# A decoder trunk on eight cores: the first FFN's output product goes from three split passes to plain fp32

## The chip, the cores and the metric

The kernel runs on one Trainium2 chip, on its 8 cores, as one program with different inputs per core; the cores do not talk to each other. The metric is the device time of the slowest core in microseconds (us), in fp32 throughout. TensorE's tracks are called PE (matmuls) and PEld (weight loads) here, VectorE is DVE, ScalarE is ACT, GpSimd is POOL, and SP is the engine whose queue issues the weight loads from HBM. L1225 means line 1225 of the kernel.

## The reference

Two layers on a sequence of 512 tokens with 1024 features. Each has a mixer and then a gated FFN; the change touches the FFN of layer 0 alone.

```python
D_MODEL = 1024; SEQ = 512; DEPTH = 2
FFN_HIDDEN = 2816
def swiglu_ffn(h, w_in, w_out):
    g, u = jnp.split(h @ w_in, 2, axis=-1)
    return (jax.nn.silu(g) * u) @ w_out

def reference(x, ...):
    for i in range(DEPTH):
        h = rms_norm(x, mixer_norm_w[i])
        if i % 2 == 0:
            x = x + forgetting_attention(h, attn_w_in[0], attn_b_f[0], attn_w_out[0])
        else:
            x = x + spatial_gating_mixer(h, sgu_w_in[0], sgu_ln_g[0], ...)
        x = x + swiglu_ffn(rms_norm(x, ffn_norm_w[i]), ffn_w_in[i], ffn_w_out[i])
    return rms_norm(x, final_norm_w)
```

## The kernel before

**Who computes what.** A core owns 64 tokens of the output. For attention and the first FFN it works on the 128 tokens of its chunk, from the spatial mixer's `su` part on only on its own 64.

**Items.** All large weights are cut into 106 items of 1 MB (128 partitions x 2048 fp32 numbers), read once each by every core. They are numbered in the order in which PE uses them: `v` 0 to 3, `q` 4 to 7, `k` 8 to 11, `ao` (attention's output) 12 to 15, `in0` 16 to 37 (first FFN, input), `out0` 38 to 48 (first FFN, output), `sv` 49 to 56, `su` 57 to 64, `so` 65 to 72 (spatial mixer), `in1` 73 to 94, `out1` 95 to 105 (second FFN). The last two come in four pieces each. After each item's last matmul PE increments the semaphore `items_used` (`used`).

**Rooms.** An item lies in one of 11 raw slots or in one of 8 "rooms", stretches of SBUF that are free for part of the program (`high1`, `high2`, `high3`, `own`, `queries`, `values0`, `inputs0`, `inputs1`). The table `ROOM` gives each room's first and last item number for which it may serve; `plan_loads` hands every item, in the order of loading, the place that comes free first. SP issues the loads in that order, each behind a wait on `items_used` for the item that lay there before (`BEFORE`). With all places but the two `inputs` rooms in use there are 17, so a load then waits until PE is done with the item 17 before it. Before the change `inputs0` serves item 23 alone and `inputs1` item 29 alone.

**Split and plain products.** fp32r, a reduced form of fp32, is multiplied in one pass but carries fewer bits. A split item is therefore cut in two: ACT copies the raw item as fp32r (`hi`, L570), DVE subtracts that from the raw item (`lo`, L865) and writes the rest over the raw one; the features are cut in the same way, and PE multiplies high by low, high by high and low by high (`product`, L1225 to L1227), three matmuls for one. ACT's copies take four high buffers in turn: `HI_AFTER` says which item must be used before one is written. A plain item (the list `PLAIN`) is left as it landed, and PE multiplies fp32 by fp32 with one matmul instruction (L1418 for two `ao` items; L1534 and L1545 for everything from `su` on); the trace shows each of these as two rows. From `su` on the stationary side is only 64 tokens wide, and two such products stand side by side in the array's columns.

**The first FFN.** For j = 0 to 10 PE multiplies items 16+2j and 17+2j into 256 gate and 256 value columns; ACT takes silu (`sg`, L742), DVE multiplies (`a_tok`, L1097), PE transposes the result one round later (`turn_hidden`, L1490), and ACT and DVE write it twice into `aT`, high (`hidden_high`, L729) and rest (`hidden_low`, L1086). Then the 11 `out0` items are each multiplied with two 128-row slices of `aT` into banks 6 and 7 (`deep`, `deep_part`): 12 matmuls of 128x512 per item. After them come the residual (`x1`, L1063), the transposes of the new tokens (L1471), and the split of the features for `sv` (L714, L1071).

**The end.** After item 105 come the fold of the two halves (`fold_out`, L1611), the last norm and the store.

Of the kernel before, what the change touches and what calls it, by code (L numbers as in the profile page):

```python
# [23 lines left out]
F32 = mybir.dt.float32  # L24
# [6 lines left out]
P = 128  # L31
# [40 lines left out]
PIECED = [0, 1, N_ITEMS - 2, N_ITEMS - 1]  # L72

WHOLE = FIRST["su"]
PLAIN = [FIRST["ao"], FIRST["ao"] + 2, *range(WHOLE, N_ITEMS)]
HALVED = [*range(FIRST["k"], FIRST["ao"])]
SPLIT_AT = []
_split = 0
# [42 lines left out]
for _n in (FIRST["ao"] + 1, FIRST["ao"] + 3, FIRST["in0"], FIRST["in0"] + 1):  # L121
# [4 lines left out]

ROOM = {"high1": (5, N_ITEMS), "high2": (6, N_ITEMS), "high3": (FIRST["k"] - 1, N_ITEMS), "own": (FIRST["k"] - 1, N_ITEMS),
        "queries": (9.5, N_ITEMS), "values0": (9.7, N_ITEMS), "inputs0": (FIRST["ao"] - 1, 23),
        "inputs1": (FIRST["ao"] - 1, 31)}

LOADS = [*range(23), *range(24, 29), 23, *range(29, N_ITEMS)]

# [23 lines left out]
def build_program(nc):  # L156
# [20 lines left out]
    with ctx:  # L177
# [25 lines left out]
        for i in range(1, HI_SLOTS):  # L203
# [54 lines left out]

        top[0] = base  # L260
        aT = place("aT", [P, KF, 2, P], F32R)
        aT2 = at("aT2", [P, KF, OWN], F32, base)

        shift_rows = at("shift_rows", [G + 1, P], F32, base)

        assert ROOM["inputs0"][1] == FIRST["in0"] + 7 and ROOM["inputs1"][1] < FIRST["in0"] + 2 * CHUNKS
        room_at["inputs0"] = base + 3 * (KF // CHUNKS) * 8 * P
        room_at["inputs1"] = room_at["inputs0"] + 4 * ITEM
        assert room_at["inputs1"] + 4 * ITEM <= top[0]

        v = at("v", [P, GW], F32, room_at["inputs1"])
        assert base + 4 * KF * OWN <= room_at["inputs0"]
        sum_rows = at("sum_rows", [G + 1, G * OWN], F32, room_at["inputs0"])
        y2 = at("y2", [P, D], F32, room_at["inputs0"])
        wsT = at("wsT", [P, G, OWN], F32, room_at["inputs0"] + 4 * G * OWN)
        high2 = place("high2", [P, ITEM], F32R)
        xT = place("xT", [P, KD, OWN])
        assert top[0] <= values_at
# [66 lines left out]
        half_out = sem("half_out")  # L346
        x1_done, x1_sq, x1_turned = sem("x1_done"), sem("x1_sq"), sem("x1_turned")
        hh_done, hl_done, xT_copied = sem("hh_done"), sem("hl_done"), sem("xT_copied")
        silu_done, a_done, a_turned, ah_done, al_done = (sem(n) for n in ("silu_done", "a_done", "a_turned", "ah_done",
                                                                          "al_done"))  # L350
        vg_done, stats_done, vc_done, mix_scaled = (sem(n) for n in (
            "vg_done", "stats_done", "vc_done", "mix_scaled"))
        tiles_marked, rstd_ready, vc_pool = sem("tiles_marked"), sem("rstd_ready"), sem("vc_pool")
# [200 lines left out]
        def _(act):  # L554
# [169 lines left out]
            tokens_squared(0)  # L724
            hi(19)

            def hidden_high(j):
                act.wait_ge(a_turned, j + 1)
                nc.scalar.activation(aT[:, 2 * j:2 * j + 2, 0, :], quad(bank[j % 2])[:, 0:2, :], ACT.Copy)\  # L729
                    .then_inc(ah_done, 1)  # L730

            for j in range(CHUNKS):
                n = FIRST["in0"] + 2 * j
                if j == 0:
                    act.wait_ge(r_done, 2)
                else:
                    hi(n + 4)
                    hidden_high(j - 1)
                act.wait_ge(items_used, n + 2)

                ge(act, a_done, j - 1)
                nc.scalar.activation(sg[:, j % 2, :], bank[4 + j % 2][:, 0:HALFB], ACT.Silu, scale=r_col[:, 0:1])\  # L742
                    .then_inc(silu_done, 1)
                if j == 0:
                    hi(n + 4)
                hi(n + 5)
            for i in range(CHUNKS - 1):
                hi(FIRST["out0"] + i + 4)
                if i == 0:
                    hidden_high(CHUNKS - 1)  # L750

            features_high(1, N_SGU)
# [90 lines left out]
        def _(dve):  # L844
# [236 lines left out]
            scale_from(2, 1, r_col[:, 0:1])  # L1081
            lo(19)

            def hidden_low(j):
                dve.wait_ge(ah_done, j + 1)
                nc.vector.tensor_tensor(aT[:, 2 * j:2 * j + 2, 1, :], quad(bank[j % 2])[:, 0:2, :],  # L1086
                                        aT[:, 2 * j:2 * j + 2, 0, :].bitcast(F32), ALU.subtract).then_inc(al_done, 1)

            for j in range(CHUNKS):
                n = FIRST["in0"] + 2 * j  # L1090
                if j >= 1:
                    lo(n + 4)
                    hidden_low(j - 1)
                dve.wait_ge(silu_done, j + 1)

                ge(dve, a_turned, j - 1)
                nc.vector.scalar_tensor_tensor(out=a_tok[:, j % 2, :], in0=bank[4 + j % 2][:, HALFB:BLK],  # L1097
                                               scalar=r_col[:, 0:1], in1=sg[:, j % 2, :], op0=ALU.mult,
                                               op1=ALU.mult).then_inc(a_done, 1)
                if j == 0:  # L1100
                    lo(n + 4)
                lo(n + 5)
            for i in range(CHUNKS - 2):
                lo(FIRST["out0"] + i + 4)
                if i == 0:
                    hidden_low(CHUNKS - 1)

            residual(1, 6, FIRST["sv"])
# [100 lines left out]
        def _(pe):  # L1210
# [274 lines left out]
            def turn_hidden(j):  # L1485
                pe.wait_ge(a_done, j + 1)

                ge(pe, al_done, j - 1)
                for e in range(2):
                    ins = nc.tensor.transpose(quad(bank[j % 2])[:, e, :], a_tok[:, j % 2, e * P:(e + 1) * P], ident[:, :])  # L1490
                ins.then_inc(a_turned, 1)
# [9 lines left out]
                if j >= 1:  # L1501
                    turn_hidden(j - 1)
            for i in range(CHUNKS):
                pe.wait_ge(al_done, i + 1)
                deep(FIRST["out0"] + i, 6, lambda k: (aT[:, k, 0, :], aT[:, k, 1, :]), 2 * i, i == 0, i == CHUNKS - 1)
                if i == 0:
                    turn_hidden(CHUNKS - 1)

# [227 lines left out]
```

## Time and profile before

| | us |
|---|---|
| runs of the kernel | 410.01, 410.55 and 424.06, median 410.55 |
| profiled execution: span of the slowest core (3) | 411.1 |
| spans of the eight cores in it | 406.3 to 411.1 |
| PE busy on core 3 | 390.2 of 411.1 |
| DVE, ACT, POOL busy | 223.2, 215.7, 43.2 |
| HBM read by the core | 115.75 MB |

The profile gives one time, the span from the first to the last instruction; the execution that it shows has no other time of its own. It stands 0.55 us above the median, so nothing measurable lies around the span, and a change of the slowest core's span is read as the same change of the median. The third run, 424.06, was disturbed and is not what the sums refer to.

### The profile page before, as it was taken

What the parts mean: (1) busy time and instruction counts of PE and PEld (TensorE: products, weight loads), DVE (VectorE), ACT (ScalarE), POOL (GpSimd) and SP (SyncE); (2) the same over time, 40 slices, a digit from 0 to 9 for tenths busy, and PEclk for the clock granted to TensorE, in tenths of its full rate; (3) what the DMA queues carried; (4) which work ended last, traced back from release to release, by engine and by line L of the source; (5) the groups of instructions that cost most, each with busy time, mean ns of one, the idle gap of its engine ahead of it and who ended that gap; (6) DMA issues with size and microseconds to landing.
All of it is one profiled execution on the core that took longest, in us unless ns stands there. A gap on an engine that the chain in (4) does not pass through costs nothing.

```text
span 411.1 us, 4936 instructions; the slowest of 8 cores (406.3 to 411.1 us)
## 1 busy us (share of the span) xinstructions
PE 390.2 (95%) x1918; PEld 265.1 (64%) x1918; DVE 223.2 (54%) x273; ACT 215.7 (52%) x282; POOL 43.2 (11%) x42
## 2 busy tenths in 40 slices
PE   8989999989999998999999999999999899999973
PEld 7768878868787655788888888774543444444222
DVE  2895746746554449899998887796200210000004
ACT  5944436565666667988777866883120331212102
POOL 2442000311121100000000000125240000000000
PEclk9999999999999999999999999999999999999998
DMA  8999999992445699999999999999999999999960
GB/s 199 331 311 328 322 329 259 320 344 65 143 128 128 165 297 285 254 322 302 309 298 324 337 333 329 328 326 326 348 327 335 330 341 331 327 341 332 319 221 26
DMA packets 19801, 116.31 MB, mean 283 GB/s; under 512 B 2610, under 2 KB 3011, under 8 KB 6724
## 3 DMA queue, kind: packets, MB, share of 16 engines
q1 hardware_dynamic: 19040, 114.89, 87.6%
q10 hardware_dynamic: 740, 1.12, 0.9%
q8 instruction: 15, 0.25, 0.2%
q14 instruction: 6, 0.05, 0.0%
HBM read 115.75 MB, written 0.26 MB: 282 GB/s over the span
## 4 chain that ended last, share of the span: by engine, by line
PE 69%; DVE 11%; DMA 10%; ACT 5%; issue 2%; SPq 1%; ACTq 0%; DVEq 0%
PE bank L1225 14%; PE bank L1227 14%; PE bank L1226 14%; PE bank L1534 10%; DMA raw_high<-w_out 8%; PE bank L1545 5%; PE bank L1555 3%; DVE wl_high L865 3%; DVE wl L865 2%; DMA raw<-w_pieces 2%; DVE xl L904 2%; ACT high L570 2%; PE bank L1365 2%; PE bank L1356 1%; PE bank L1611 1%
## 5 line engine op out<-in xcount | busy, mean ns | idle before, releaser
L865 DVE TENSOR_TENSOR wl<-raw,high 128x2048 fp32r<-128x2048 f32 x19 | 43.3, 2288 | 5.3 <-ACT high L570 5.2
L570 ACT ACTIVATE high<-raw 128x2048 fp32r<-128x2048 f32 x19 | 36.6, 1925 | 4.9 <-PE bank L1227 4.9
L1227 PE MATMUL bank<-high,hT 128*128 128x512 f32 x92 | 36.2, 394 | 0.0
L1226 PE MATMUL bank<-high,hT 128*128 128x512 f32 x92 | 36.2, 393 | 0.0
L1534 PE MATMUL bank<-raw,h_own 128*64 128x512 f32 x152 | 35.5, 599 | 0.0
L865 DVE TENSOR_TENSOR wl<-raw,wh 128x2048 fp32r<-128x2048 f32 x13 | 29.6, 2288 | 4.8 <-ACT wh L570 4.8
L1164 DVE TENSOR_TENSOR xT<-xT,bank 128x256 f32<-128x256 f32 x4 | 1.7, 421 | 50.5 <-PE bank L1611 50.5
L1178 DVE TENSOR_TENSOR aT<-bank,sg 128x128 f32<-128x128 f32 x11 | 3.2, 291 | 46.7 <-ACT sg L827 46.7
L1225 PE MATMUL bank<-wl,hT 128*128 128x512 f32 x68 | 27.7, 407 | 0.6 <-DVE wl L865 0.6
L1225 PE MATMUL bank<-xl,kh 128*128 128x512 f32 x64 | 26.4, 413 | 1.5 <-DVE wl L871 1.5
L570 ACT ACTIVATE wh<-raw 128x2048 fp32r<-128x2048 f32 x13 | 24.8, 1913 | 4.9 <-PE bank L1227 2.6
L1226 PE MATMUL bank<-xh,kh 128*128 128x512 f32 x64 | 25.3, 395 | 0.0
L1227 PE MATMUL bank<-xh,wl 128*128 128x512 f32 x64 | 25.2, 394 | 0.0
L1555 PEld LDWEIGHTS bank<-fold_r,y 128*128 128x128 f32 x120 | 14.5, 191 | 12.2 <-issue 12.2
L1534 PEld LDWEIGHTS bank<-raw,h_own 128*64 128x64 f32 x152 | 10.0, 136 | 18.1 <-issue 17.6
L791 ACT ACTIVATE y<-bank 128x512 f32<-128x512 f32 x15 | 9.0, 597 | 23.4 <-PE bank L1534 23.4
L1225 PE MATMUL bank<-wl,xh 128*128 128x512 f32 x48 | 19.3, 402 | 1.9 <-DVE wl L853 1.9
L865 DVE TENSOR_TENSOR wl_high<-raw_high,high 128x2048 fp32r<-128x2048 f32 x7 | 17.6, 2520 | 4.6 <-ACT high L570 4.6
L1227 PEld LDWEIGHTS bank<-high,hT 128*128 128x128 f32 x92 | 17.3, 188 | 4.2
L1226 PEld LDWEIGHTS bank<-high,hT 128*128 128x128 f32 x92 | 17.3, 188 | 3.4
L1227 PE MATMUL bank<-wh,xl 128*128 128x512 f32 x48 | 19.0, 396 | 0.0
L1226 PE MATMUL bank<-wh,xh 128*128 128x512 f32 x48 | 19.0, 395 | 0.0
(270 smaller groups left out, 834.9 us busy)
## 6 DMA issues: line engine op xcount, KB each, us to landing
raw<-w_in SPq DMA_DIRECT2D x26, 1024.0 KB, 17.3
raw<-w_out SPq DMA_DIRECT2D x13, 1024.0 KB, 8.8
raw_high<-w_in SPq DMA_DIRECT2D x9, 1024.0 KB, 15.6
raw<-w_so SPq DMA_DIRECT2D x6, 1024.0 KB, 16.0
raw<-w_sv SPq DMA_DIRECT2D x5, 1024.0 KB, 10.1
raw<-w_su SPq DMA_DIRECT2D x5, 1024.0 KB, 12.6
raw<-w_q SPq DMA_DIRECT2D x4, 1024.0 KB, 22.3
raw<-w_k SPq DMA_DIRECT2D x4, 1024.0 KB, 28.3
```

The lines of the kernel that those rows point to most:

```text
L570: nc.scalar.activation(hi_of(n), raw_of(n), ACT.Copy).then_inc(w_hi, 1)
L791: nc.scalar.activation(y[:, b, :], bank[4 + b][:, :], ACT.Copy).then_inc(y_copied, 1)
L865: nc.vector.tensor_tensor(lo_of(n), raw_of(n), hi_of(n).bitcast(F32), ALU.subtract).then_inc(w_lo, 1)
L904: nc.vector.scalar_tensor_tensor(out=xl[:, k, :], in0=x_in[:, k, :], scalar=nw[:, N_ATT, k:k + 1], in1=xh[:, k, :].bitcast(F32), op0=ALU.m ...
L1225: nc.tensor.matmul(out_, a[0], b[1], start=start, stop=False)
L1226: nc.tensor.matmul(out_, a[0], b[0], start=False, stop=False)
L1227: return nc.tensor.matmul(out_, a[1], b[0], start=False, stop=stop)
L1356: ins = nc.tensor.transpose(quad(bank[4 + h % 2])[:, j, :], E[:, h % 2, j * P:(j + 1) * P], ident[:, :])
L1365: ins = nc.tensor.matmul(quad(bank[6 + p // 4])[MINE[a], p % 4, :], V[:, h // 8, j, h % 8 * HD:(h % 8 + 1) * HD], ET[:, a, j * P:(j + 1) * ...
L1534: ins = nc.tensor.matmul(bank[b][side(kk % 2), :], h_own[:, kk, :], piece(raw_of(n), k), start=kk < 2, stop=kk >= KD - 2)
L1545: ins = nc.tensor.matmul(bank[6 + b][side(k), :], lhs(k), piece(raw_of(n), 2 * k + b), start=first, stop=last)
L1555: ins = nc.tensor.matmul(octo(bank[b])[:, i, :], y[:, b, i * P:(i + 1) * P], fold_r[:, r, :], start=True, stop=True)
```

## The change

The `out0` items join `PLAIN`: ACT and DVE no longer split them, and PE multiplies each with four plain matmuls instead of twelve split ones. `aT` is kept once, as fp32: ACT's copy stays, DVE's `hidden_low` goes, and what waited for it waits for ACT's copy (`aT_done`). The loop over an item is now by output half first, then by slice. `aT` takes half the room; the assignment of addresses keeps the later tensors where they were, and `inputs1`, which lay under the second part of the old `aT`, may now serve items up to 48.

```diff
-PLAIN = [FIRST["ao"], FIRST["ao"] + 2, *range(WHOLE, N_ITEMS)]
+PLAIN = [FIRST["ao"], FIRST["ao"] + 2, *range(FIRST["out0"], FIRST["sv"]), *range(WHOLE, N_ITEMS)]
...
-        "inputs1": (FIRST["ao"] - 1, 31)}
+        "inputs1": (FIRST["ao"] - 1, FIRST["sv"] - 1)}
...
-        aT = place("aT", [P, KF, 2, P], F32R)
+        aT = place("aT", [P, KF, P])
+        top[0] += 4 * KF * P
...
-        room_at["inputs0"] = base + 3 * (KF // CHUNKS) * 8 * P
-        room_at["inputs1"] = room_at["inputs0"] + 4 * ITEM
+        room_at["inputs0"] = base + 3 * (KF // CHUNKS) * 4 * P
+        late = base + 3 * (KF // CHUNKS) * 8 * P
+        room_at["inputs1"] = late + 4 * ITEM
...
-            def hidden_high(j):
+            def hidden_copy(j):
                 act.wait_ge(a_turned, j + 1)
-                nc.scalar.activation(aT[:, 2 * j:2 * j + 2, 0, :], quad(bank[j % 2])[:, 0:2, :], ACT.Copy)\
-                    .then_inc(ah_done, 1)
+                nc.scalar.activation(aT[:, 2 * j:2 * j + 2, :], quad(bank[j % 2])[:, 0:2, :], ACT.Copy)\
+                    .then_inc(aT_done, 1)
...
-            def hidden_low(j):
-                dve.wait_ge(ah_done, j + 1)
-                nc.vector.tensor_tensor(aT[:, 2 * j:2 * j + 2, 1, :], quad(bank[j % 2])[:, 0:2, :],
-                                        aT[:, 2 * j:2 * j + 2, 0, :].bitcast(F32), ALU.subtract).then_inc(al_done, 1)
...
             for i in range(CHUNKS):
-                pe.wait_ge(al_done, i + 1)
-                deep(FIRST["out0"] + i, 6, lambda k: (aT[:, k, 0, :], aT[:, k, 1, :]), 2 * i, i == 0, i == CHUNKS - 1)
+                n = FIRST["out0"] + i
+                pe.wait_ge(aT_done, i + 1)
+                landed(n)
+                for b in range(2):
+                    for k in range(2):
+                        ins = nc.tensor.matmul(bank[6 + b][:, :], aT[:, 2 * i + k, :], piece(raw_of(n), 2 * k + b),
+                                               start=i + k == 0, stop=i + k == CHUNKS)
+                    if i == CHUNKS - 1 and b == 0:
+                        ins.then_inc(half_out, 1)
+                used(ins)
```

How the instructions move. **PE**, at the start of `out0` in the kernel before: the end of item 38, the last transposes of `a_tok`, and the beginning of item 39 (`wl` is an item's low part, `high_103` and `wh` high buffers).

```order
L1225 MATMUL bank<-wl,aT 128x512
L1226 MATMUL bank<-high_103,aT 128x512
L1227 MATMUL bank<-high_103,aT 128x512
L1490 MATMUL bank<-ident,a_tok 128x128 x2
L1225 MATMUL bank<-wl_high_137,aT 128x512
L1226 MATMUL bank<-wh,aT 128x512
L1227 MATMUL bank<-wh,aT 128x512
```

The same place and the rest of `out0` in the changed kernel; L1483 are the transposes, L1464 the first work after `out0`.

```order
L1483 MATMUL bank<-ident,a_tok 128x128 x2
L1502 MATMUL bank<-raw,aT 128x512 x4
L1483 MATMUL bank<-ident,a_tok 128x128 x2
L1502 MATMUL bank<-raw_high_129,aT 128x512 x4
L1502 MATMUL bank<-raw_own,aT 128x512 x4
L1502 MATMUL bank<-raw,aT 128x512 x12
L1502 MATMUL bank<-raw_queries,aT 128x512 x4
L1502 MATMUL bank<-raw_values_131,aT 128x512 x4
L1502 MATMUL bank<-raw,aT 128x512 x4
L1502 MATMUL bank<-raw_inputs_133,aT 128x512 x4
L1502 MATMUL bank<-raw,aT 128x512 x4
L1464 MATMUL bank<-ident,x_109 128x128 x8
```

Twelve matmuls of an item have become four, nothing else stands between them, and one of the items now lies in `inputs1`.

**DVE**, from the last chunks of the first FFN to the residual, before (each L865 splits one item):

```order
L1097 SCALAR_TENSOR_TENSOR a_tok_116<-bank4,r_col_67,sg_115 128x256
L865 TENSOR_TENSOR wl_50<-raw_49,high1_108 128x2048
L865 TENSOR_TENSOR wl_50<-raw_49,high2_103 128x2048
L1086 TENSOR_TENSOR aT_96<-bank0,aT_96 128x2x128
L865 TENSOR_TENSOR wl_50<-raw_49,wh_51 128x2048
L865 TENSOR_TENSOR wl_queries_142<-raw_queries_134,high3_110 128x2048
L865 TENSOR_TENSOR wl_values0_139<-raw_values0_131,high1_108 128x2048
```

and in the changed kernel, down to the residual and the split after it:

```order
L1092 SCALAR_TENSOR_TENSOR a_tok_116<-bank5,r_col_67,sg_115 128x256
L1092 SCALAR_TENSOR_TENSOR a_tok_116<-bank4,r_col_67,sg_115 128x256
L866 TENSOR_TENSOR wl_50<-raw_49,high1_108 128x2048
L866 TENSOR_TENSOR wl_50<-raw_49,high2_103 128x2048
L1064 TENSOR_TENSOR x1_109<-x1_109,bank6 128x512
L1064 TENSOR_TENSOR x1_109<-x1_109,bank7 128x512
```

The splits of items 38 to 48 are gone; those of 49 and 50 still stand before the residual, and that of 51 behind the features, as before.

**SP**, the loads from the end of `out0` to `sv`, before:

```order
L444 DMA raw_values0_131<-w_out0 128x2048
L444 DMA raw_49<-w_out0 128x2048 x3
L444 DMA raw_49<-w_sv 128x2048 x3
L444 DMA raw_high1_127<-w_sv 128x2048
L444 DMA raw_49<-w_sv 128x2048
```

and now:

```order
L445 DMA raw_values0_131<-w_out0 128x2048
L445 DMA raw_49<-w_out0 128x2048
L445 DMA raw_inputs1_133<-w_out0 128x2048
L445 DMA raw_49<-w_out0 128x2048
L445 DMA raw_49<-w_sv 128x2048 x4
L445 DMA raw_high1_127<-w_sv 128x2048
```

Item 47 goes into `inputs1` when item 29 is used, where it waited for item 30. Items 47 to 64 so wait for the item 18 before them instead of 17; `inputs1` may not serve beyond item 48, and from item 65 on every load waits for the same item as before.

## Rows read from the trace of the kernel before

**Rows 1.** The page, part 2: 40 slices of the span.

```profile
DMA  8999999992445699999999999999999999999960
GB/s 199 331 311 328 322 329 259 320 344 65 143 128 128 165 297 285 254 322 302 309 298 324 337 333 329 328 326 326 348 327 335 330 341 331 327 341 332 319 221 26
```

**Rows 2.** Chain that ended last, core 3, its end (start, length).

```profile
361.55 33.72 DMA raw_high<-w_out
...
395.41 6.64 PE bank L1545 x24
```

**Rows 3.** Waits of PE in 376:405, core 3 (total, times, longest).

```profile
PE bank L1545 <- DMA raw<-w_out: 2.1, 2, 1.4
PE bank L1545 <- DMA raw_high<-w_out: 1.0, 1, 1.0
```

**Rows 4.** PE in time order, core 3: first out1 item, the fold.

```profile
376.72 1.89 PE L1545 MATMUL bank<-raw_queries,aT 128*64 128x512 f32 x8
...
401.98 2.00 PE L1611 MATMUL bank<-fold,y 128*128 128x64 f32 x16
```

**Rows 5.** The same of core 4, with the last item before the fold.

```profile
377.71 1.89 PE L1545 MATMUL bank<-raw_queries,aT 128*64 128x512 f32 x8
...
396.06 2.63 PE L1545 MATMUL bank<-raw_high,aT 128*64 128x512 f32 x8
398.63 2.00 PE L1611 MATMUL bank<-fold,y 128*128 128x64 f32 x16
```

**Rows 6.** The same of core 0: first out1 item, start of the fold.

```profile
378.52 1.89 PE L1545 MATMUL bank<-raw_queries,aT 128*64 128x512 f32 x8
...
399.44 2.00 PE L1611 MATMUL bank<-fold,y 128*128 128x64 f32 x16
```

**Rows 7.** Cores: span and mean granted TensorE clock.

```profile
core 0: 408.7 us, clock 0.984
...
core 3: 411.1 us, clock 0.996
core 4: 407.6 us, clock 0.991
```

**Rows 8.** PE in time order, core 3: out0, first matmul to what follows.

```profile
225.56 0.47 PE L1225 MATMUL bank<-wl,aT 128*128 128x512 f32 x1
...
228.42 0.38 PE L1490 MATMUL bank<-ident,a_tok 128*128 128x128 f32 x2
...
256.44 0.60 PE L1471 MATMUL bank<-ident,x 128*128 128x128 f32 x4
```

**Rows 9.** PE in order of time, core 3: a whole plain item, number 14.

```profile
152.04 3.59 PE L1418 MATMUL bank<-raw,oN 128*128 128x512 f32 x8
```

**Rows 10.** Instructions of tile raw: ns (min/median/max), first and last start.

```profile
L1418 PE MATMUL bank<-raw,oN x16: 590/592/697, 139.3 to 155.0; 128*128 128x512 f32 x16
```

**Rows 11.** Windows, core 3: PE, PEld, DVE, ACT, POOL busy, clock, DMA, GB/s.

```profile
225.60:256.60 31.00, 31.00 (x138) 25.12 (x137) 26.07 (x15) 22.06 (x14) 0.00 (x0) 1.00 1.00 335
256.60:283.20 26.60, 24.55 (x109) 18.77 (x108) 21.34 (x25) 17.76 (x26) 8.13 (x5) 1.00 0.99 328
164.50:213.00 48.50, 48.19 (x216) 38.80 (x215) 45.09 (x37) 40.57 (x36) 0.00 (x0) 1.00 0.98 297
```

**Rows 12.** The three longest waits of PE in 225:376, core 3.

```profile
PE bank L1534 <- DVE h_own L898: 1.2, 1, 1.2
PE bank L1225 <- DVE wl_high L865: 1.1, 2, 0.8
PE bank L1225 <- DVE wl L865: 0.6, 1, 0.6
```

**Rows 13.** DMA issues of two windows (105:125, 250:285): us to landing.

```profile
raw_queries<-w_in SPq DMA_DIRECT2D x1, 1024.0 KB, 6.0
...
raw<-w_so SPq DMA_DIRECT2D x6, 1024.0 KB, 16.0
```

**Rows 14.** One window of core 0, 326:331, same columns as rows 11.

```profile
326.00:331.00 5.00, 4.21 (x12) 1.38 (x14) 2.17 (x6) 1.90 (x3) 0.00 (x0) 0.66 0.99 342
```

More of the change, by code:

```diff
@@ L260, in build_program @@
         top[0] = base
-        aT = place("aT", [P, KF, 2, P], F32R)
+        aT = place("aT", [P, KF, P])
+        top[0] += 4 * KF * P
         aT2 = at("aT2", [P, KF, OWN], F32, base)
         shift_rows = at("shift_rows", [G + 1, P], F32, base)
-        assert ROOM["inputs0"][1] == FIRST["in0"] + 7 and ROOM["inputs1"][1] < FIRST["in0"] + 2 * CHUNKS
-        room_at["inputs0"] = base + 3 * (KF // CHUNKS) * 8 * P
-        room_at["inputs1"] = room_at["inputs0"] + 4 * ITEM
+        assert ROOM["inputs0"][1] == FIRST["in0"] + 7 and ROOM["inputs1"][1] < FIRST["sv"]
+        room_at["inputs0"] = base + 3 * (KF // CHUNKS) * 4 * P
+        late = base + 3 * (KF // CHUNKS) * 8 * P
+        room_at["inputs1"] = late + 4 * ITEM
         assert room_at["inputs1"] + 4 * ITEM <= top[0]
         v = at("v", [P, GW], F32, room_at["inputs1"])
[L273 to L276, printed above, removed]
+        assert base + 4 * KF * OWN <= late
+        sum_rows = at("sum_rows", [G + 1, G * OWN], F32, late)
+        y2 = at("y2", [P, D], F32, late)
+        wsT = at("wsT", [P, G, OWN], F32, late + 4 * G * OWN)
         high2 = place("high2", [P, ITEM], F32R)
@@ L348, in build_program @@
         hh_done, hl_done, xT_copied = sem("hh_done"), sem("hl_done"), sem("xT_copied")
-        silu_done, a_done, a_turned, ah_done, al_done = (sem(n) for n in ("silu_done", "a_done", "a_turned", "ah_done",
-                                                                          "al_done"))
+        silu_done, a_done, a_turned, aT_done = (sem(n) for n in ("silu_done", "a_done", "a_turned", "aT_done"))
         vg_done, stats_done, vc_done, mix_scaled = (sem(n) for n in (
@@ L737, in _ @@
                     hi(n + 4)
-                    hidden_high(j - 1)
+                    hidden_copy(j - 1)
                 act.wait_ge(items_used, n + 2)
@@ L749, in _ @@
                 if i == 0:
-                    hidden_high(CHUNKS - 1)
+                    hidden_copy(CHUNKS - 1)
             features_high(1, N_SGU)
@@ L1092, in _ @@
                     lo(n + 4)
-                    hidden_low(j - 1)
                 dve.wait_ge(silu_done, j + 1)
@@ L1104, in _ @@
                 lo(FIRST["out0"] + i + 4)
-                if i == 0:
-                    hidden_low(CHUNKS - 1)
             residual(1, 6, FIRST["sv"])
@@ L1486, in turn_hidden @@
                 pe.wait_ge(a_done, j + 1)
-                ge(pe, al_done, j - 1)
+                ge(pe, aT_done, j - 1)
                 for e in range(2):
```

## Prediction, made before the changed kernel was run

> **What bounds the kernel now.** I read the DMA line of the slices first, then the end of the chain of waits, then the end on other cores. Apart from attention (slices 10 to 14) the DMA engines are busy in nine tenths of nearly every slice, at 320 to 340 GB/s in the second half [rows 1]. The chain confirms that the loads set the end of the slowest core: its last long link is a load issued at 361.55 that lands 33.72 us later, and what follows is the last three items on PE [rows 2]. A reader who stops here concludes that PE has room. How much is told by the last stretch. On core 3 PE needs 25.26 us from the first `out1` item (376.72) to the fold (401.98) [rows 4], with two kinds of DMA waits of 2.1 and 1.0 us in it [rows 3]. Core 4 runs the same instructions in 20.92 us (377.71 to 398.63) with no such wait; only its last item takes 2.63 where an equal one takes 1.89, 0.74 us for the last pieces [rows 5]. Without waits the stretch thus costs 20.92 - 0.74 = 20.18 us. PE's room before the loads' end is then 25.26 - 20.18 = 5.1 us on core 3, but 0.74 us on core 4 and, by 399.44 - 378.52 = 20.92 us, the same on core 0 [rows 5, 6]. Those two have shorter spans, 407.6 and 408.7 against 411.1 [rows 7]. So two limits, loads and PE, end within some us of each other, and what PE gains is worth nothing while what it loses beyond 0.7 to 5.1 us is paid in full.
>
> **The PE work that changes.** Before, the 11 `out0` items run from 225.56 to 256.44, 30.88 us with one pair of transposes in it, which begins at 228.42 and holds PE for some 0.2 us [rows 8]: 30.68 us for the items, 2.79 each or 0.2325 for each of 132 matmuls. PE is busy for all of this window's 31.00 us and waits for nobody [rows 11], so the stage is PE's and its length is PE's work.
> After, an item is four plain products over the full array, eight rows of the trace. The kernel has such work: item 14 is eight rows of the same shape, merged as 152.04 plus 3.59 us [rows 9]; one lasts 592 ns [rows 10], so the seven steps between their starts take 3.59 - 0.59 = 3.00 us, 0.429 each, and an item 8 x 0.429 = 3.43 us. The stage costs 11 x 3.43 = 37.7 us, **7.0 us more**. I exclude a smaller price: the cheaper plain rows of the later stages (20.92 us for 11 items with a fold, rows 5) are 64 tokens wide, two side by side, which 128 tokens can't be.
>
 By that an item goes from 12 to 16 passes of equal length, which would be 11 x 2.79 / 3 = 10.2 us more; the measured plain row is cheaper than two such passes (0.429 against 0.465 us), so the rows decide for 7.0.
>
> **What goes from ACT and DVE.** Eleven splits on each and eleven of DVE's copies into `aT`. In the `out0` window DVE is busy for 26.07 and ACT for 22.06 of 31 us, and PE waits for neither [rows 11]: worth nothing there. In `in0` PE is busy for 48.19 of 48.50 us [rows 11], so at most 0.3 us could come back. The window behind `out0` is different: PE is idle for 2.05 of 26.60 us [rows 11], its waits there being for splits of `sv` items (1.1 and 0.6) [rows 12]. If the free engines could split these ahead, 1.7 us would come back. They can't: items 49 to 51 get their high parts early now, but item 52's copy still stands on ACT behind the new features and their squares, and those behind the residual, the end of `out0`; items 53 to 56 wait for high buffers of 49 to 52, whose uses haven't moved against each other. I take 0, with 1.7 us as the lower bound. Behind the last `out0` item stand the same residual and transposes. The new wait (PE for `aT_done`) falls away from a chain one link shorter than before; for the last chunk it has ten items' time.
>
> **The loads.** SP's waits are on PE's uses, so a slower PE issues later. Item 47 is loaded at the use of 29 instead of 30, about 2.9 us sooner (two items in each round and the transposes). In 164.5:213 the loads make only 297 GB/s against 335 later [rows 11], so part of that is won: 0 to 2.9 us for the end of the loads, I take 1. Against it, every load from item 65 on is issued 7.0 us later. Such loads now take 16.0 us from issue to landing, where one that finds the engines idle takes 6.0 [rows 13]: 10 us of queue, of which 7.0 go and 3 stay. Loads 47 to 64 lose 0.6 us more with each item used, less the 2.9 won, and their queue holds too. The loads stay busy and end where they did or 1 us sooner, near 400 on core 3.
>
> **The sum.** PE reaches `out1` 7.0 us later and runs through it in 20.18 us, as the loads are there. The fold starts at 376.72 + 7.0 + 20.18 = 403.9 on core 3 (now 401.98, +1.9), at 377.71 + 27.2 = 404.9 on core 4 (+6.3), at 378.52 + 27.2 = 405.7 on core 0 (+6.3). Spans: 413.0, 413.9 and 415.0. PE, not the loads, ends last on each. Core 0 is late because its clock was granted at 0.66 in the window 326:331, its lower level for a part of it [rows 14], behind the first fold; whether some core has that again is luck, and without it core 4 is the slowest. The slowest span rises from 411.1 by 2.8 (413.9) to 3.9 us (415.0). I take 3.6: **410.55 + 3.6 = 414.2 us**, 0.9% slower.
>
> **Rivals.**
> *The loads keep the end.* Core 3's limit was the loads, and if its kind of core stays the slowest, the time is that of the last landing: unchanged, or 1 to 2.9 us sooner by the item won, 407.7 to 410.6, say 409.5. It takes that PE's 7.0 us shrink to under about 1 us on cores 0 and 4, so 6 of them must come back. The PE waits behind `out0` hold 2.05 us and those for the later norm 1.2 [rows 11, 12]; all together are 3.3. This is the case of a gain, and rows 5 and 6 speak against it. 0.12.
> *Part comes back.* The 1.7 us of split waits vanish: 412.5. 0.12, within the forecast's range.
> *Equal passes.* PE's plain item costs 16 passes of 0.2325, 3.72 us, so 10.2 and not 7.0 us: 414.2 + 3.2 = 417.4. This is what the page's count gives. Rows 9 speak against it. 0.05.
> *The loads run dry.* If the queue left at items 65 to 72 isn't 3 us but nothing (the 6.0 us is a load that meets idle engines; under full load of all cores it may be 9), each item there waits for its use. PE's delay is then joined by a gap in the loads. It decides only from 3 us of lost loading on: the fold on core 3 is then due at 401.98 - 1 + 3, which is PE's 403.9. Each us beyond comes in full, so that 7 lost give 410.55 + 6 = 416.6, and 10 lost, a gap of over 1 us at each of these eight items, 419.6, over 2% slower. 0.08, most of it below that.
> *The edit does not do what it says.* The extra room is empty in effect, as the loads are no longer the limit; this costs nothing in any case above.
>
> **How the numbers follow.** Forecast 0.63 (412.8 to 415.8), part comes back 0.12, loads keep the end 0.12, equal passes 0.05, loads run dry 0.08. The range leaves out half of the case of the kept end below and half of the dry loads above: 409.5 to 418.0. About 2% is what a measurement of this kernel can tell from no change, 402.3 and 418.8 here. Faster by more than that: 0.02, for something that no row shows. Slower by more: 0.05, the dry loads at their worst and the equal passes with lost clock. Within: 0.93.
>
> **What would show it.** `out0` on PE at 37.7 us plus transposes, no wait in it; the window behind it as long as before (26.6 us) with the same 1.7 us of waits for DVE; no PE wait for a DMA in `out1` on any core; `w_so` loads landing 8 to 10 us after issue; DVE busy about 223.2 - 11 x 2.29 - 11 x 0.42 = 193 us. Wrong would be the forecast if the plain item on PE took another time than 3.43 us, if the `sv` window shrank, or if PE still waited for `w_out` loads at the end.

## The result, and the profile after

The changed kernel is **slower by 2.0%**: the ratio to the kernel before is 1.020, with a 95% interval of 1.0176 to 1.0224. That is +8.2 us (0.020 x 410); the time is 418.4 us (the mean of 417.83, 418.56 and 418.70), where 414.2 was forecast and the range ended at 418.0. The mechanism named (PE's longer `out0`, paid at the end) is there; the forecast had less than half of its size. The median over all six runs is 424.83, since in three of them, the profiled one among them, some cores had a lower clock than the rest (430.96 to 432.48); cores 2 to 5 of the profiled execution had not, and are read here.

The changed kernel's cores (span, mean granted TensorE clock):

```profile
core 2: 416.7 us, clock 0.984
core 3: 412.9 us, clock 0.994
core 4: 414.8 us, clock 0.989
core 5: 414.6 us, clock 0.994
```

Core 3 was forecast at 413.0, core 4 at 413.9. PE in order of time on core 3: the start of `out0`, and what follows it (start, length, line, tiles; eight rows are one item).

```profile
225.01 3.60 PE L1502 MATMUL bank<-raw,aT 128*128 128x512 f32 x8
228.45 0.38 PE L1483 MATMUL bank<-ident,a_tok 128*128 128x128 f32 x2
228.66 3.60 PE L1502 MATMUL bank<-raw_high,aT 128*128 128x512 f32 x8
232.10 3.60 PE L1502 MATMUL bank<-raw_own,aT 128*128 128x512 f32 x8
...
263.00 0.60 PE L1464 MATMUL bank<-ident,x 128*128 128x128 f32 x4
```

From start to start an item takes 232.10 - 228.66 = 3.44 us, as forecast (3.43, from [rows 9, 10]), with no idle time ahead of any. The stage takes 263.00 - 225.01 = 37.99 us from its first item where it took 30.88 [rows 8]: +7.1, the same on all eight cores. Against [rows 11], the windows of `out0` and of what follows it up to the end of `sv`, core 3 (length, then busy time of PE, PEld, DVE, ACT and POOL, granted clock, DMA share, GB/s):

```profile
225.00:263.20 38.20, 38.20 (x94) 17.06 (x93) 5.66 (x4) 6.54 (x6) 0.00 (x0) 1.00 0.93 318
263.20:290.10 26.90, 24.52 (x108) 18.65 (x106) 21.32 (x25) 17.76 (x25) 8.37 (x5) 1.00 0.89 295
```

ACT and DVE have lost some three quarters of their work in `out0` (22.06 to 6.54, 26.07 to 5.66), and the stage behind has not become shorter: 26.9 us, where it had 26.60. Its waits on PE, same core:

```profile
PE bank L1218 <- DVE wl L866: 1.4, 2, 0.8
PE bank L1535 <- DVE h_own L899: 1.2, 1, 1.2
PE bank L1218 <- DVE wl_high L866: 0.7, 1, 0.7
PE bank L1464 <- DVE x L1064: 0.3, 1, 0.3
```

These are all of PE's waits from 225 to 405: the waits for a DMA of [rows 3] are gone, and those for splits are 2.1 us, not the 1.7 of [rows 12]. The loads behind the plain items land sooner, 9.1 us after issue where it was 16.0 [rows 13]:

```profile
raw<-w_so SPq DMA_DIRECT2D x6, 1024.0 KB, 9.1
```

The end of core 3, against [rows 4]:

```profile
402.04 1.89 PE L1546 MATMUL bank<-raw,aT 128*64 128x512 f32 x8
403.85 2.00 PE L1612 MATMUL bank<-fold,y 128*128 128x64 f32 x16
```

The fold starts at 403.85, forecast 403.9; the last weights had landed at 396.8, where the forecast had them near 400. DVE is busy for 194.9 us (193 forecast). On this core nearly every number of the forecast stands, and yet the time does not. The fit of the fold is in part luck: core 3 reached `out0` 0.55 us earlier than in [rows 8], which made up for 0.1 us more in `out0` and 0.4 us more in the stage behind.

### The profile page after: what moved, and what is told of

Its sections match the earlier page's. It is cut to its first block, busy times and chain, and to the rows that moved or that the text cites. A ratio compares the mean times of both kernels' runs of the same rounds, so it can differ in the third digit from the quotient of the medians.

```text
span 430.5 us, 4804 instructions; the slowest of 8 cores (412.9 to 430.5 us)
## 1 busy us (share of the span) xinstructions
PE 416.3 (97%) x1874; PEld 274.6 (64%) x1874; DVE 196.1 (46%) x251; ACT 194.4 (45%) x271; POOL 45.5 (11%) x42
## 4 chain that ended last, share of the span: by engine, by line
PE 84%; DVE 8%; ACT 4%; DMA 1%; issue 1%; ACTq 0%; SPq 0%; DVEq 0%
PE bank L1218 13%; PE bank L1535 13%; PE bank L1219 13%; PE bank L1220 13%; PE bank L1502 9%; PE bank L1546 8%; PE bank L1556 4%; PE bank L1358 2%; DVE xl L905 2%; PE bank L1349 2%; PE bank L1411 2%; DMA raw<-w_pieces 1%; ACT high L571 1%; DVE wl L866 1%; DVE wl_high L866 1%
## 5 line engine op out<-in xcount | busy, mean ns | idle before, releaser
L866 DVE TENSOR_TENSOR wl<-raw,high 128x2048 fp32r<-128x2048 f32 x16 | 36.6, 2301 | 10.1 <-ACT high L571 10.1
L571 ACT ACTIVATE high<-raw 128x2048 fp32r<-128x2048 f32 x16 | 30.5, 1914 | 1.1 <-PE bank L1220 1.1
L1218 PE MATMUL bank<-wl,hT 128*128 128x512 f32 x72 | 29.7, 413 | 0.6 <-DVE wl L866 0.6
L1218 PE MATMUL bank<-xl,kh 128*128 128x512 f32 x64 | 29.0, 453 | 0.7 <-DVE wl L872 0.7
L1219 PE MATMUL bank<-xh,kh 128*128 128x512 f32 x64 | 27.7, 433 | 0.0
L1220 PE MATMUL bank<-xh,wl 128*128 128x512 f32 x64 | 27.7, 432 | 0.0
L866 DVE TENSOR_TENSOR wl<-raw,wh 128x2048 fp32r<-128x2048 f32 x10 | 22.7, 2287 | 4.1 <-ACT wh L571 4.1
L1218 PE MATMUL bank<-wl,xh 128*128 128x512 f32 x48 | 20.4, 426 | 1.5 <-DVE wl L854 1.5
L1502 PE MATMUL bank<-raw,aT 128*128 128x512 f32 x48 | 21.3, 592 | 0.0
L571 ACT ACTIVATE wh<-raw 128x2048 fp32r<-128x2048 f32 x10 | 19.1, 1910 | 3.3 <-DMA raw<-w_v 3.0
L1220 PE MATMUL bank<-wh,xl 128*128 128x512 f32 x48 | 20.2, 421 | 0.0
L1219 PE MATMUL bank<-wh,xh 128*128 128x512 f32 x48 | 20.2, 420 | 0.0
## 6 DMA issues: line engine op xcount, KB each, us to landing
raw<-w_out SPq DMA_DIRECT2D x13, 1024.0 KB, 19.8
```

The source lines that it names most:

```text
L571: nc.scalar.activation(hi_of(n), raw_of(n), ACT.Copy).then_inc(w_hi, 1)
L866: nc.vector.tensor_tensor(lo_of(n), raw_of(n), hi_of(n).bitcast(F32), ALU.subtract).then_inc(w_lo, 1)
L1218: nc.tensor.matmul(out_, a[0], b[1], start=start, stop=False)
L1219: nc.tensor.matmul(out_, a[0], b[0], start=False, stop=False)
L1220: return nc.tensor.matmul(out_, a[1], b[0], start=False, stop=stop)
L1502: ins = nc.tensor.matmul(bank[6 + b][:, :], aT[:, 2 * i + k, :], piece(raw_of(n), 2 * k + b), start=i + k == 0, stop=i + k == CHUNKS)
```

## The experiments

Two questions: is PE's longer item the whole cost, or does the rest of the change (splits, copies, room, loads) add or return something; and why is it 8 us where core 3 moved by 1.8? All runs compare with the kernel before on the same chip.

### First group: four kernels on a chip with a low clock

**Plain items on PE alone**, in the kernel before. All splits and copies stay; PE multiplies the low part of the weights by the high part of the features, which is not what the reference asks.

```diff
-                deep(FIRST["out0"] + i, 6, lambda k: (aT[:, k, 0, :], aT[:, k, 1, :]), 2 * i, i == 0, i == CHUNKS - 1)
+                n = FIRST["out0"] + i
+                ready(n)
+                for b in range(2):
+                    for k in range(2):
+                        ins = nc.tensor.matmul(bank[6 + b][:, :], aT[:, 2 * i + k, 0, :].bitcast(F32), piece(lo_of(n), 2 * k + b).bitcast(F32),
+                                               start=i + k == 0, stop=i + k == CHUNKS)
...
```

> The kernel before with PE's part of the change alone: ACT and DVE still split the out0 items and write aT twice, PE still waits for both, but multiplies each item with four plain fp32 matmuls instead of twelve fp32r ones (it reads the low part as if it were the item, so the FFN's output is left wrong). Theory A (PE's 7.0 us are paid in full, because in a usual execution PE and not the loads ends last): 7 to 8 us slower than before, equal to the changed kernel within 1 us. Theory B (the loads run dry behind out0): slower than the changed kernel by some us, since this one lacks the extra room, 10 us or more over before. Theory C (the cost comes from what the change does to the sv stage through the early splits of items 49 to 51): clearly less than the changed kernel, about 3 to 5 us over before.

**The rest alone**: the changed kernel with three reduced-form matmuls for each plain one, on data that is at hand, so that PE's work in `out0` is that of before. Its products are not the reference's.

```diff
-        aT = place("aT", [P, KF, P])
+        aT = place("aT", [P, KF, P], F32R)
...
-                        ins = nc.tensor.matmul(bank[6 + b][:, :], aT[:, 2 * i + k, :], piece(raw_of(n), 2 * k + b),
-                                               start=i + k == 0, stop=i + k == CHUNKS)
+                        for r in range(3):
+                            ins = nc.tensor.matmul(bank[6 + b][:, :], aT[:, 2 * i + k, :], hT[:, 4 * k + 2 * b:4 * k + 2 * b + 2, :, :].rearrange("p k a t -> p (k a t)"),
+                                                   start=i + k + r == 0, stop=i + k == CHUNKS and r == 2)
```

> The changed kernel with PE's price undone: no splits of the out0 items, aT once, the extra room, but twelve fp32r matmuls per item, with the normed features as the moving side (the FFN's output is left wrong). Theory A: the time of the kernel before within 1 us, since splits, copies and room are worth nothing; out0 takes 31 us on PE. Theory B: the same or up to 2 us faster, by the room. Theory C: 3 us or more slower than before, although PE's work is the same.

**Half-sized loads** for the eight items of `so`, in the kernel before and in the changed one: these loads bring half of the bytes, and PE multiplies the half that came twice, so that loads can't set the end. The mixer's output is then not the reference's.

```diff
+                    w = ITEM // 2 if FIRST["so"] <= n < FIRST["in1"] else ITEM
-                    sp.dma_start(raw_of(n), source(n)).then_inc(w_loaded[SLOT[n]], 16)
+                    sp.dma_start(raw_of(n)[:, 0:w], source(n)[:, 0:w]).then_inc(w_loaded[SLOT[n]], 16)
...
-                        ins = nc.tensor.matmul(bank[6 + b][side(k), :], lhs(k), piece(raw_of(n), 2 * k + b),
+                        ins = nc.tensor.matmul(bank[6 + b][side(k), :], lhs(k), piece(raw_of(n), b if n < FIRST['in1'] else 2 * k + b),
```

> The kernel before with the eight so items loaded by half only (4 MB less, some 12 us of loading; PE reads the loaded halves twice, so the mixer's output is left wrong). PE's work is untouched and the loads can't end last any more. Theory A (PE ends last in a usual execution before the change): 0 to 1 us faster than before. If the loads set the end as in the profiled execution of before: 2.5 to 4 us faster.

> The changed kernel with the same lighter loads of the so items. Theory A: the time of the changed kernel within 0.7 us, and 7 to 8.5 us above the same edit of the kernel before. Theory B (loads run dry and delay the end): 2 us or more below the changed kernel.

Medians: before 428.06 (426.53 to 429.42), plain items alone 431.32 (+3.3), the rest alone 425.73 (-2.3), light loads before 427.26 (-0.8), light loads after 435.07 (+7.0; 7.8 above its partner). Here every kernel is some 4% slower than on the other chips, and the reason is in the clock column. Core 1 in `out0`: the plain items alone, then light loads before, then light loads after.

```profile
228.30:266.30 38.00, 38.00 (x92) 16.86 (x91) 26.19 (x15) 21.93 (x14) 0.00 (x0) 1.00 1.00 330
```

```profile
230.20:264.10 33.90, 33.90 (x138) 28.00 (x136) 26.13 (x15) 22.02 (x14) 0.00 (x0) 0.86 1.00 334
```

```profile
231.60:272.30 40.70, 40.70 (x92) 17.75 (x91) 5.67 (x4) 6.53 (x6) 0.00 (x0) 0.93 0.88 293
```

On every core the granted clock read 0.81 for stretches, the longest of 100 us, and its mean in `out0` differed from kernel to kernel and from core to core: 0.93 to 1.00 with plain items alone, 0.88 to 0.91 with the rest alone, 0.81 to 0.86 with light loads before, 0.89 to 0.93 with light loads after. `out0` lasted 38.0, 33.9 and 40.8 us on core 1 for that reason. The first two kernels so can't be read as parts of a sum: their clocks differ as well as their work. The pair with light loads differs by 7.8 us, about PE's price, but its clocks differ too (over the whole span cores 4 to 7 have 0.918 to 0.919 before and 0.923 to 0.933 after). It is no more than a first hint that the loads hide nothing.

### Second group: both kernels again, and the wait behind `out0`

On a chip with full clock, both kernels unchanged.

> The kernel before, unchanged, for a second profile of it. Theory A (the profiled execution that the prediction rested on had late loads, and PE ends last in a usual one): most cores, the slowest among them, show no DMA wait of PE in out1, and where the clock is full the slowest span is 1 to 3 us below the 411.1 us of the first profile. Rival D (the loads always end last on the slowest core): again 2 to 4 us of DMA waits in out1 on the slowest core.

> The changed kernel, unchanged, on the same chip. Theory A: 7.5 to 8.5 us over the kernel before on this chip; out0 on PE 38.2 us against 31.0 at full clock, the sv stage 0.5 to 1 us longer on average of the cores, every other stage the same. Rival D: 3 to 4 us over before.

Before: 409.48 us, ratio 0.9986 (0.9971 to 1.0). Changed: 418.76, ratio 1.0197 (1.0173 to 1.022). The kernel before, its slowest core and core 3:

```profile
core 3: 405.3 us, clock 0.996
...
core 7: 408.6 us, clock 0.985
```

PE on its core 7, at the end:

```profile
395.91 1.89 PE L1545 MATMUL bank<-raw,aT 128*64 128x512 f32 x8
397.62 1.89 PE L1545 MATMUL bank<-raw_high,aT 128*64 128x512 f32 x8
399.44 2.00 PE L1611 MATMUL bank<-fold,y 128*128 128x64 f32 x16
```

This is the row that was missing from the forecast. In this execution of the **unchanged** kernel no core shows a wait for a load in `out1`, which takes 20.2 us on seven cores and 20.4 on core 3; the last load lands 1.1 to 4.3 us before PE has used the last item, and the slowest span is 408.6, not the 411.1 of [rows 7]. The device time of this execution was 410.57: **2.0 us more than its slowest span**. In 88 executions of this and the next group and of the first comparison the difference is 1.9 to 2.15 us.

In the first profile, by contrast, six of the eight cores wait for loads in `out1`, and three of them have spans above 410 us at full clock, core 3 and these two:

```profile
core 2: 410.9 us, clock 0.994
...
core 6: 410.2 us, clock 0.994
```

```profile
PE bank L1545 <- DMA raw_high<-w_out: 2.0, 1, 2.0
PE bank L1545 <- DMA raw<-w_out: 1.9, 2, 1.5
```

The last two lines are core 2's. Only cores 0 and 4 [rows 5, 6] show no such wait. In the 41 executions of the kernel before in the table below, 143 cores have a mean clock of 0.993 or more, and the longest span among them is 407.9 us. So that execution was an unusual one as a whole; why its loads were late is open.

Averages over them (mean of all cores; mean of the slowest core; device time):

| kernel | executions | all cores | slowest core | device time |
|---|---|---|---|---|
| before, second chip, first set | 16 | 406.4 | 408.0 | 410.0 |
| before, second chip, second set | 8 | 406.4 | 407.4 | 409.4 |
| before, third chip | 17 | 406.3 | 407.8 | 409.8 |
| changed, second chip | 4 | 414.2 | 416.4 | 418.4 |
| plain items on PE alone, third chip | 4 | 414.3 | 416.4 | 418.3 |
| the rest alone, third chip | 10 | 405.7 | 407.4 | 409.4 |

Over all 41 executions of before the slowest core has 407.8 us and the device time is 409.8. So the mean core loses 7.8 us and the slowest 8.6, 7.1 of which are PE's in `out0`. Part of the rest is behind `out0`: from the last `out0` item to the last `sv` item eight cores of before take 26.3 to 26.8 us (mean 26.6) and eight of the changed kernel 27.0 to 27.5 (mean 27.2). Core 6 shows one reason. First before: GpSimd's work for the mixing weights, and beside it the one split (2.29 us elsewhere) that it stretches.

```profile
274.60 2.76 POOL L524 TENSOR_TENSOR wsT<-wsT,wmask 128x1024 f32<-128x1024 f32 x1 [7.92 <-DMA wmask<-mix_mask]
```

```profile
275.62 3.89 DVE L865 TENSOR_TENSOR wl_high<-raw_high,high 128x2048 fp32r<-128x2048 f32 x1
```

The same core in the changed kernel:

```profile
276.67 2.44 POOL L525 TENSOR_TENSOR wsT<-wsT,wmask 128x1024 f32<-128x1024 f32 x1 [2.78 <-DMA wmask<-mix_mask]
279.05 0.94 POOL L530 MEMSET sum_rows<- 16x1024 f32 x1
280.07 5.14 POOL L533 TENSOR_SCALAR_AFFINE_SELECT sum_rows<-sum_rows 16x1024 f32<-16x1024 f32 x2
```

```profile
278.09 3.17 DVE L866 TENSOR_TENSOR wl<-raw,high 128x2048 fp32r<-128x2048 f32 x1 [0.84 <-ACT high L571]
281.19 3.13 DVE L866 TENSOR_TENSOR wl_high<-raw_high,wh 128x2048 fp32r<-128x2048 f32 x1
284.84 2.52 DVE L866 TENSOR_TENSOR wl<-raw,high 128x2048 fp32r<-128x2048 f32 x1
```

The stage as a whole is 7.2 us later here (its first split starts at 266.29, before at 259.06), GpSimd's mask only 2.1. It comes 5.2 us earlier in the stage, because the mask and the mixing weights, loaded through ACT's queue, land sooner here (`wsT` 10.0 us after issue before, 6.5 now, the mask 12.6 and 7.5). Its mask and its selects then meet three splits instead of one, and PE waits 1.5 + 0.5 us. The Trainium skill, "SBUF — State Buffer", section "SBUF: two separate sides", says that VectorE with two SBUF inputs and GpSimd hold their shared ports in turn, each for a whole instruction. Before, the overlap of 275.62 with the end of the mask at 277.36 is 1.74 us and the split is 1.60 longer than its fellows, which agrees.

That is not the whole reason. GpSimd's mask is early on five cores of this execution (0, 3, 5, 6 and 7). On cores 1, 2 and 4 it stands 18.6 to 19.8 us into the stage, where it stands at 18.2 to 19.2 before, and a single split of 3.9 us meets it; yet these three have the longest stages, 27.4 and 27.5 us. There ACT is late. Its issue of the mask's DMA and its copy for a later split, on core 7 before and on core 1 after:

```profile
263.47 0.56 ACTq L759 DMA_DIRECT2D wmask<-mix_mask  x1
...
266.30 1.94 ACT L570 ACTIVATE high<-raw 128x2048 fp32r<-128x2048 f32 x1
```

```profile
268.87 1.35 ACTq L760 DMA_DIRECT2D wmask<-mix_mask  x1
...
272.73 1.94 ACT L571 ACTIVATE high<-raw_high 128x2048 fp32r<-128x2048 f32 x1
```

From issue to copy 3.86 us pass instead of 2.83: ACT's five DMA issues take longer, and the copies behind them and then the splits are 1.0 us later. Why an issue takes 1.35 instead of 0.56 us is not shown.

To test what the stage's length is worth, **GpSimd late** (kernel before) and **splits early** (changed kernel: DVE splits two `sv` items more before the residual, and ACT makes the copy of item 52 there). ACT's part of the second edit is like DVE's and not printed:

```diff
             pool.wait_ge(ws_loaded, 32)
+            pool.wait_ge(w_lo, lo_count(FIRST["su"] - 1, 0))
```

> The kernel before with one more wait: GpSimd masks the mixing weights (L524 and what follows) only after DVE's last split of an sv item. Theory E (DVE's splits in the sv stage take 3.8 to 4.5 instead of 2.29 us when GpSimd's elementwise work runs beside them, and PE waits for that): all splits there take 2.29 us, the sv stage is 0.3 to 1 us shorter on most cores, and, since PE ends last, so is the kernel, 0 to 1 us. Rival: the stage is as long, as ACT's queue and not DVE sets it.

```diff
-            for i in range(CHUNKS - 2):
+            for i in range(CHUNKS):
                 lo(FIRST["out0"] + i + 4)
...
-            lo(FIRST["sv"] + 2)
...
-            lo(FIRST["sv"] + 3)
```

> The changed kernel with the splits of items 51 and 52 moved ahead of the residual, where ACT and DVE stand idle since the change (the high buffers are free by then). Theory F (the idle engines can give back the sv stage's waits for splits): 1.5 to 3 us below the changed kernel, no wait of PE for a split before item 54, still 4 us or more over before. Rival: 0 to 0.5 us, since items 53 to 56 are what PE waits for, and these still stand behind the features on ACT.

GpSimd late, core 0: all splits take their 2.29 us, GpSimd starts behind them, and the stage shrinks to 25.3 to 25.8 us on all eight cores. But now the last item waits for its loads, 2.65 us instead of 1.89 here, and `out1` takes 0.2 to 4.0 us more than 20.2 on seven cores:

```profile
277.97 2.41 POOL L525 TENSOR_TENSOR wsT<-wsT,wmask 128x1024 f32<-128x1024 f32 x1 [11.22 <-DVE wl_high L866]
```

```profile
391.72 1.89 PE L1546 MATMUL bank<-raw,aT 128*64 128x512 f32 x8
393.44 2.65 PE L1546 MATMUL bank<-raw_high,aT 128*64 128x512 f32 x8
```

The median is 409.76, ratio 0.9989 (0.9974 to 1.0004): the mean core gains 0.6 of the 1.1 us, the slowest nothing that can be told. So in these profiles of the kernel before PE stands 1 to 4 us behind the loads: what it loses is paid at once, what it gains is soon stopped. Splits early: 417.19, ratio 1.0161 (1.014 to 1.0183), about 1.5 us better than the changed kernel beside it, with the stage at 25.0 to 26.7 (mean 25.7) and no wait for a split in it on core 6. In that kernel, where the last load lands 4 us or more ahead of PE, a shorter stage does pay.

### Third group: the parts again on a quiet chip

**Plain items on PE alone**, as before, but with the high parts of the weights, so that the data is like the real one; again not the reference's product.

```diff
-                        ins = nc.tensor.matmul(bank[6 + b][:, :], aT[:, 2 * i + k, 0, :].bitcast(F32), piece(lo_of(n), 2 * k + b).bitcast(F32),
+                        ins = nc.tensor.matmul(bank[6 + b][:, :], aT[:, 2 * i + k, 0, :].bitcast(F32), piece(hi_of(n), 2 * k + b).bitcast(F32),
```

> The first experiment's question again, on whatever clock this chip grants: the kernel before in which PE multiplies each out0 item with four plain matmuls, of the item's high part this time (so the FFN's output is right only to its high parts), with all splits and both copies of aT kept and without the extra room. Theory A: 7.2 us of PE are paid in full once the 0 to 2 us between loads and PE are used up, 6.5 to 8 us over before; the sv stage as long as in the changed kernel, since it hangs on the loads' queue and not on the splits. Theory B (loads run dry without the room): over 9 us. Theory C (the early splits of 49 to 51 cost the sv stage): 6 us or less, with an sv stage as before.

> The second experiment again: the changed kernel with twelve fp32r matmuls per out0 item in place of the four plain ones (its moving side is the normed features, so the FFN's output is left wrong). Theory A: the kernel before within 1 us, 0 to 1 us faster where the room's earlier loads count. Rival: more than 1.5 us faster, which would make the freed engines or the room worth something.

**The changed kernel with the old room**, item 47 loaded where it was:

```diff
-        "inputs1": (FIRST["ao"] - 1, FIRST["sv"] - 1)}
+        "inputs1": (FIRST["ao"] - 1, 31)}
```

> The changed kernel with the room inputs1 given out once, as before (every load again waits for the item 17 before it). Theory A: the changed kernel's time within 0.7 us, as PE ends last by 5 to 8 us; the last load lands 1 to 3 us later against PE. Rival (the room pays in the end): 1.5 to 3 us slower than the changed kernel.

And **GpSimd late with light loads** in the kernel before, both edits as shown above:

> The kernel before with GpSimd's masking behind the last split, and the so items loaded by half (the mixer's output is left wrong). The late masking alone shortened the sv stage by 1.1 us and left the time where it was, with every core waiting for its last load. If the loads stand right behind PE in the kernel before, lifting them lets the 1.1 us through: 0.8 to 1.6 us faster than before. Rival (the stage's gain is lost again on PE): no difference.

Measured against before: plain items alone **1.0222** (1.0204 to 1.024), the rest alone **0.999** (0.9973 to 1.0008), old room 1.0222 (1.0206 to 1.0239; its last loads land at 396.6 to 400.1, in the changed kernel at 396.0 to 401.3, and not 1 to 3 us later as expected), GpSimd late with light loads 1.0 (0.9975 to 1.0024). The rest alone, its slowest core and that core's `out0`:

```profile
core 4: 407.6 us, clock 0.988
```

```profile
224.80:255.30 30.50, 30.50 (x138) 25.14 (x137) 5.36 (x4) 6.56 (x6) 0.00 (x0) 1.00 1.00 349
```

With 11 splits on each engine gone, PE still needs 30.3 us from the first item to the next stage (30.9 before), and nothing more comes back. PE's part alone reproduces the whole cost within the intervals; splits, copies and room together are worth nothing measurable. Plain items alone cost 8.7 us by the medians, more than the 6.5 to 8 expected; the loads did not run dry, as `out1` takes 20.2 us on every core and the last load lands 4 us or more ahead. Its `sv` stage is 26.3 to 27.0 us on seven cores, mean 26.8, and 29.9 on core 5, where the granted clock fell; with the rest alone it is 26.5 to 27.0. So the full lengthening shows only with both parts together, and what it is worth in the time can't be separated: the kernel that lacks most of it is no faster.

The last kernel missed its expectation of 0.8 to 1.6 us: most cores are shorter (403.8 to 405.6), but in the profiled execution cores 4 and 5 take 409.8 and 408.0 with `sv` at 28.1 us, where the granted clock fell, and they set the time. Over its ten runs the mean core has 405.6 us, 0.7 less than before and hardly less than with GpSimd late alone (405.8). It is inconclusive on what a shorter stage is worth, and so the reading that late loads stop the gain rests on the profile of GpSimd late alone.

## Why the prediction missed

**The price of `out0`: right.** 3.44 us an item, 7.1 for the stage, 7.0 forecast; 10.2 by equal passes is ruled out.

**Freed engines return nothing: right, and slightly too mild.** The lower bound was 1.7 gained; the stage became 0.6 us longer on the mean core. On five cores GpSimd met more of DVE's splits, on three ACT's DMA issues took longer, and the step had looked at neither. This was sized wrong: 0 forecast, +0.6 measured in the stage.

**Loads: right where it counted.** 9.1 us to landing (forecast 8 to 10), no stall, and PE last on every core. They ended at 396.8 on core 3, where near 400 was forecast from the first profile's late ones. The room was empty in effect.

**The sum: here it failed.** The step is "The slowest span rises from 411.1 by 2.8 (413.9) to 3.9 us (415.0). I take 3.6: 410.55 + 3.6". Two errors sit in it, and both look harmless.
1. The base. 411.1 was core 3 in an execution in which the loads of six cores were late; on core 3 they hid 5.1 of the 7.1 us. In a usual execution the slowest span is 407.8, and in the second profile it belongs to a core that PE ends, so nothing is hidden. That the first profile was unusual could be worked out only with the second error mended:
2. "Nothing measurable lies around the span." The device time is the slowest span plus 2.0 us. So the profiled execution took about 413.1 us by that difference (an estimate, as it has no device time of its own), 2.6 above the median, and a sum that starts from its span must not be set on the median as a difference. From the forecast's own spans the time is 415.0 + 2.0 = **417.0**; as a difference from a usual execution it is 415.0 - 407.8 = 7.2, where 3.6 was taken.

What remains to 418.4 is 1.4 us: the slowest core of the changed kernel has 416.4 where 415.0 was forecast, for core 0. One core of each kernel with the same two falls of the clock, near 161 us and behind the fold ahead of `in1`, shows where such a rest lies. The stages are counted from first product to first product, in us:

| | reaches `out0` | `out0` | `sv` | `su`, `so` | `in1` | `out1` | fold to end | span |
|---|---|---|---|---|---|---|---|---|
| before, first profile, core 0 | 225.5 | 30.9 | 26.9 | 43.5 | 51.7 | 20.9 | 9.3 | 408.7 |
| before, second chip, core 7 | 226.6 | 30.9 | 26.6 | 43.5 | 51.7 | 20.2 | 9.1 | 408.6 |
| changed, core 2 | 226.6 | 38.0 | 27.4 | 43.5 | 51.8 | 20.2 | 9.3 | 416.7 |

Core 2 stands 1.7 us above the 415.0: 1.1 of it arose before `out0`, where nothing was changed, 0.5 in `sv`, 0.1 in `out0` and 0.1 in `in1`. So the core from which 415.0 was worked out had come to `out0` early for a core with two falls: six others with the same two falls, of four kernels, reach it at 226.1 to 226.7. The forecast named one of its falls [rows 14]; the other was in its span as well:

```profile
159.00:164.00 5.00, 4.62 (x15) 3.54 (x16) 4.18 (x10) 4.97 (x13) 0.00 (x0) 0.66 0.91 297
```

Told apart by their mean clock (0.993 and more, 0.988 to 0.991, 0.986 and less; in the profiles at full clock these are cores with none, one and two falls before the end, while 0.992 can be either and is left out), cores of before have mean spans of 405.6, 406.9 and 408.2 (143, 108 and 24 cores) and cores of the changed kernel 412.9, 414.8 and 416.7 (27, 22 and 5). The change thus costs a core 7.3 to 8.5 us, the most where the clock fell twice. Why a fall shows as 1.3 us in the first and 1.9 in the second is not shown.

None of the prediction's three signs of being wrong came: the item took 3.44 us, the stage behind did not shrink, PE waited for no `w_out` load. Signs for the change's own steps don't guard the base on which the sum is set.

**The rivals.** The kept end (0.12) was the opposite of what happened: no core kept its load end. Part back, equal passes and dry loads didn't occur. No rival had the case that came, that the profiled execution was not a usual one.

## What to carry to other kernels

Before a change of the slowest core is put on a median, ask whether the profiled execution is a median one: set its span plus what lies around it (2.0 us here) beside the median, and read all its cores. Late loads on most cores of one execution can be an accident of that execution: here a second profile had none. Room that one profile shows is no room until another shows it too. When two engines' ends lie within a few us, a loss is paid in full, and a gain may be cut short, so count losses on the core whose engine is already last.

## What the runs showed of the hardware

- **Between the slowest span and the device time lie 2.0 us** (1.9 to 2.15, 88 executions).
- **The granted clock can depend on the chip.** On one chip it read 0.81 for stretches in every kernel, and `out0` ran at means of 0.81 to 1.00; in the profiles of the later groups the same stage stood at 1.00. The Trainium skill, "TensorE: Matmul & The Clock Gate", section "Seeing it yourself", tells of a peak-current limiter at 13/16, 0.8125, which depends on the data. The 0.81 agrees with it. The part of the data is suggested and not shown: the stage had 0.93 to 1.00 with low parts and 0.81 to 0.93 with whole weights, each in one execution, and cores 2 and 3 read 0.93 or 0.94 with both.
- **A clock fall of a few us behind a fold.** Core 7 of the kernel before in 322:335 against core 3 of the same execution, same columns as above:

```profile
322.00:335.00 13.00, 11.76 (x55) 4.76 (x51) 3.73 (x11) 5.20 (x8) 0.00 (x0) 0.87 0.99 339
```

```profile
322.00:335.00 13.00, 11.76 (x66) 5.59 (x64) 4.02 (x12) 5.91 (x10) 0.00 (x0) 1.00 1.01 350
```

  A part of the window is at the lower of the two levels (1.2 of 2.4 GHz); PE was idle for 1.24 of the 13 us on both cores. The stage `in1` then takes 51.7 to 51.8 us from its first product instead of 50.1, and none to five of eight cores show it in a profile.
- **GpSimd's elementwise work stretches DVE's splits.** On core 6 of the changed kernel transfers on another queue landed 3.5 to 5 us sooner after issue and set GpSimd to work beside DVE's splits, which went from 2.29 to 3.17 us. With GpSimd held back behind them, in the kernel before, all six of core 0 took 2.27 to 2.29.
